# A decoder step on one core: a third key buffer, key products first, convolution sums in PSUM

## The diff under test

Six things change together. (1) A third key buffer, `kv2`, lies in the part of the gates' tile that is written from unit 29 on; before, the same place holds x and a table, so its first gather waits for these to be read, and ScalarE's `take` of unit 29 waits for the sum of key 5, the last in that buffer. `KV_AT` says anew behind which low half a gather stands. (2) VectorE does all key products and sums before the first tap and the first logits. (3) The sums of the taps lie in PSUM (`taps_at`): channels 0 and 1 in bank 2, channel 2 in bank 3; channels 0 and 1 run in turn, channel 2 by itself between the steps of the selection. (4) Heads stand later, with exponentials and scale in tables of their own; values of head 0 wait for channel 2. (5) The value sums stand one behind another (`SUMS`), the first after unit 41; the first two value gathers stand behind low halves 31 and 34. The products for the new token move from VectorE to GpSimd, and the queries' low halves are made straight from PSUM, without the tile `qnat`. (6) Three sets of state copies move in SP's line from the projection to behind the third and fourth feed-forward loads.

```diff
+        kv.append(sb("kv2", [P, ROWS * MW], at=gates_at + 8 * T * 4))
...
+        SLOT = [0, 1, 2, 0, 1, 2, 0, 1] + [0] + [1, 0] * 4
...
-        CHAIN = 34
-
...
+        SCORES_AT = {32: 0, 36: 1, 41: 2}
+        EXP_AT = {34: 0, 38: 1, 42: 2}
+        SCALE_AT = {35: 0, 39: 1, 43: 2}
+        TURN_AT = {36: 0, 40: 1, 44: 2}
+        VALUES_AT = {38: 0, 42: 1, 44: 2}
+        CHAIN = 32
+        SUMS = ["m0", "m1", "d"] + [f"m{n}" for n in range(2, NS)]
+        SUMS_AT = {41: (0,), 42: (1,), 43: (2,), 44: (3,)}
+
+
+        KV_AT = {1: 0, 3: 1, 10: 2, 12: 3, 15: 4, 18: 5, 20: 6, 23: 7, 28: 8, 31: 9, 34: 10}
...
+        def taps_at(c):
+
+            return ps[:, 3, 0:SEQ] if c == 2 else ps[:, 2, c * SEQ:(c + 1) * SEQ]
...
-                if c in (6, 8):
-                    copy_state(c // 2 - 3)
-                if c == 9:
-                    for src, dst in ((state[0][0], state[0][2]), (state[0][1], state[0][3])):
...
+                if s == 2:
+                    for src, dst in ((state[0][0], state[0][2]), (state[0][1], state[0][3])):
+                        a = src.rearrange("l n w h e -> (l n) (w h e)")[:, P:P * P]
+                        b = dst.rearrange("l n w h e -> (l n) (w h e)")[:, 0:(P - 1) * P]
+                        sp.dma_start(b, a).then_inc(copied, 16)
+                    copy_state(0)
+            copy_state(1)
...
-                if 2 <= s <= IT_V + 1:
+                if s == 2:
+                    pool.wait_ge(bias_made, 2)
+                    pool.wait_ge(rows_out, 16)
+                    pool.wait_ge(x_turned, KD)
+                elif 3 <= s <= 7:
+                    pool.wait_ge(kred_done, s - 2)
+                elif 8 <= s <= IT_V + 1:
                     pool.wait_ge(kred_done, s - 1)
...
+                if u in KV_AT:
+                    load_kv(KV_AT[u])
+                if u == U_G + 6:
+                    new_products()
...
+            def sums(i):
+
+                if i == 0:
+                    pe.wait_ge(exp_done, 3)
+                    pe.wait_ge(padded, 3)
+                else:
+                    pe.wait_ge(vo_ready, i)
+                if SUMS[i] == "d":
+                    values_dilated()
+                else:
+                    values_moba(int(SUMS[i][1:]))
...
+                else:
+                    pe.wait_ge(conv_step[2], TAPS)
 
...
-                    values_dilated()
-                if j == CHAIN + 8:
+                    scores(SCORES_AT[j])
+                for i in SUMS_AT.get(j, ()):
+                    if i:
+                        turn_sums(i - 1)
+                    sums(i)
+
+            scores(3)
+            for i in range(4, len(SUMS)):
+                turn_sums(i - 1)
+                sums(i)
+                if i == 4:
+                    conv_mean()
...
+                if j == U_G + 8:
+                    sc.wait_ge(kred_done, 6)
...
 
-            def taps(lo, hi):
+            def taps(cs, lo, hi):
                 w = param[:, POFF["conv_w"][0]:POFF["conv_w"][1]].rearrange("p (c k) -> p c k", c=KC)
                 for k in range(lo, hi):
-                    for c in range(KC):
-                        src, acc = uext[:, c, k:k + SEQ], ca[:, c, 0:SEQ]
+                    for c in cs:
+                        src, acc = uext[:, c, k:k + SEQ], taps_at(c)
                         if k == 0:
                             v.wait_ge(u_ready, KC + 1)
                             v.wait_ge(padded, 1)
+                            v.wait_ge(nat_evac, N_U)
                             v.tensor_scalar(acc, src, w[:, c, 0:1], par("conv_b", c), ALU.mult, ALU.add
-                                            ).then_inc(conv_step, 1)
+                                            ).then_inc(conv_step[c], 1)
                         else:
-
-                            v.wait_ge(conv_step, KC * (k - 1) + c + 1)
-                            v.scalar_tensor_tensor(acc, src, w[:, c, k:k + 1], acc, ALU.mult, ALU.add
-                                                   ).then_inc(conv_step, 1)
+                            v.wait_ge(conv_step[c], k)
+                            v.scalar_tensor_tensor(ca[:, c, 0:SEQ] if k == TAPS - 1 else acc, src, w[:, c, k:k + 1], acc,
+                                                   ALU.mult, ALU.add).then_inc(conv_step[c], 1)
...
+            query_low(7)
             score_cache(3)
             norm_heads(7)
             norm_heads(8)
             sum_heads(3)
             norm_heads(9)
-            query_low(1)
+            query_low(8)
             score_cache(4)
             sum_heads(4)
             score_cache(5)
-            taps(0, 13)
-            prompt_logits(0)
             sum_heads(5)
-            new_products()
             score_cache(6)
-            prompt_probs(0)
             sum_heads(6)
             score_cache(7)
+            sum_heads(7)
+            taps((0, 1), 0, 4)
+            score_state()
+            prompt_logits(0)
+            sample_logits()
+            taps((2,), 0, 6)
+            select_blocks()
+            taps((2,), 6, 11)
+            selection_row()
+            prompt_probs(0)
+            taps((2,), 11, 16)
+            sample_maxima()
+            taps((2,), 16, 26)
+            spread_maxima()
+            taps((2,), 26, TAPS)
             prompt_logits(1)
-            sum_heads(7)
+            subtract_maxima()
+            taps((0, 1), 4, 8)
             prompt_probs(1)
-            score_state()
-            sample_logits()
-            select_blocks()
-            selection_row()
-            sample_maxima()
-            spread_maxima()
-            subtract_maxima()
-            taps(13, 19)
             sample_sums()
-            taps(19, 21)
-            sample_denominators()
+            taps((0, 1), 8, 14)
             prompt_logits(2)
-            taps(21, 27)
+            taps((0, 1), 14, 20)
             prompt_probs(2)
-            taps(27, TAPS)
+            taps((0, 1), 20, TAPS)
             sample_taps()
             prompt_logits(3)
             conv_center()
+            sample_denominators()
+            prompt_probs(3)
             outputs_dilated()
-            prompt_probs(3)
             conv_scale()
             conv_swish()
             outputs_moba()
```

More of the change, by code:

```diff
@@ L281, in build_layer @@
         wo_in = [sem(f"wo_in{s}") for s in range(2)]
-        kv_in = [sem(f"kv_in{s}") for s in range(2)]
+        kv_in = [sem(f"kv_in{s}") for s in range(3)]
         e_in = [sem(f"e_in{s}") for s in range(2)]
@@ L389, in build_layer, with spread_bank @@
         block = ctx.enter_context(nc.Block())
+        def spread_bank(n):
+            half = n % 2 * MW if n < NS else 0
+            return ps[:, SPREAD_BANK[n], half:half + (MW if n < NS else 384)]
+        def taps_at(c):
+            return ps[:, 3, 0:SEQ] if c == 2 else ps[:, 2, c * SEQ:(c + 1) * SEQ]
         def square(q):
@@ L635, in _ @@
                     gate_prompt(u - U_G - 2)
-                for s, at in enumerate(KV_AT):
-                    if at == u:
-                        load_kv(s + 2)
+                if u == NU - 1:
+                    for s in range(IT_V + 2, ITEMS):
+                        load_kv(s)
         @block.tensor
@@ L727, in natural @@
                     pe.wait_ge(x_copied, KD)
+                elif i > 3 and NAT[i - 2][0] == "q":
+                    pe.wait_ge(q_split, sum(x[0] == "q" for x in NAT[:i - 1]))
                 elif i > 3:
-                    pe.wait_ge(nat_evac, i - 1)
+                    pe.wait_ge(nat_evac, sum(x[0] != "q" for x in NAT[:i - 1]))
                 if kind in "qk":
@@ L815, in values_dilated @@
                 ins.then_inc(pvd_done, 1)
[L817 to L822 removed]
             def values_moba(n):
                 it = IT_V + n
[L827 to L829 removed]
+                pe.wait_ge(kv_in[SLOT[it]], kv_arrived[it])
+                vv = kv[SLOT[it]][:, :].rearrange("p (r c) -> p r c", c=MW)
                 for r in range(ROWS):
@@ L835, in values_moba, with turn_sums @@
                 ins.then_inc(pvm_done, 1)
-            def turn_moba(n):
-                pe.wait_ge(vo_ready, n + 2)
-                for t in range(2):
-                    ins = pe.matmul(ps[:, 7, t * 32 + 4 * n:t * 32 + 4 * n + 4], vo[:, t * P:(t + 1) * P], cst("pick4"),
-                                    start=True, stop=True)
+            def sums(i):
[8 more added lines that the diff above has]
+                    values_moba(int(SUMS[i][1:]))
+            def turn_sums(i):
+                pe.wait_ge(vo_ready, i + 1)
+                for half in range(2):
+                    if SUMS[i] == "d":
+                        at, width, pick = 64 + 16 * half, 16, "pick16"
+                    else:
+                        at, width, pick = half * 32 + 4 * int(SUMS[i][1:]), MH, "pick4"
+                    ins = pe.matmul(ps[:, 7, at:at + width], vo[:, half * P:(half + 1) * P], cst(pick), start=True, stop=True)
                 ins.then_inc(vt_done, 1)
```

(19 more changed lines are left out.)

253 lines of the change are left out of this document (102 added, 151 removed).

## The computation

```python
h = _rmsnorm(x, norm_g)
z = h @ w_in                      # conv a, b | dilated q, k, v | MoBA q, k, v | 3 gates
u = a * jax.nn.sigmoid(b)
...
br_conv = silu(layernorm(depthwise_conv(u_ext, 31 taps) + conv_b)) @ w_conv_out
br_dil  = combine(3 groups of windowed attention, 4 heads x 32) @ w_dil_out
br_moba = (block-sparse attention, 4 heads x 64) @ w_moba_out
x = x + (sum over branches of sigmoid(gate) * branch) @ w_out
x = x + jnp.square(jax.nn.relu(_rmsnorm(x, g) @ w1)) @ w2
```

## Where the time went without the edit

| | us |
|---|---|
| median of 3 runs | 536.91 (535.6 to 538.85) |
| profiled execution | 536.93 |
| its span, first to last instruction | 535.0 |
| TensorE busy in it | 483.2 (90%) |
| VectorE busy | 341.2 (64%) |
| ScalarE busy | 231.9 (43%) |
| GpSimd busy | 158.9 (30%) |
| mean granted clock of TensorE | 0.944 |

### One profiled run, no edit

How to read it: one execution, slowest core, us unless ns; L and a number is a source line. 1 busy time by engine, 2 the same in 40 slices (tenths; PEclk the granted TensorE clock), 3 DMA queues, 4 the chain that set the end, 5 groups by cost and what they waited for, 6 DMA issues and landing times.

```text
span 535.0 us, 9294 instructions
## 1 busy us (share of the span) xinstructions
PE 483.2 (90%) x3673; PEld 443.1 (83%) x3673; DVE 341.2 (64%) x471; ACT 231.9 (43%) x425; POOL 158.9 (30%) x90
## 2 busy tenths in 40 slices
PE   3999778799858979979976999999999999999997
PEld 1988577799748869958754889899999999999997
DVE  3136547589999784798541687787777774434440
ACT  6553245245236434405165526555445443333430
POOL 2871543887457625702210507100000000000000
PEclk9998799899788979979897899999999999999999
DMA  9983849699865847717887528269899989698900
GB/s 276 365 331 115 317 153 373 230 384 397 284 242 184 274 158 263 247 41 288 318 322 267 183 59 256 62 183 342 255 336 332 251 298 289 222 263 304 291 10 20
DMA packets 86235, 130.91 MB, mean 245 GB/s; under 512 B 2806, under 2 KB 82076, under 8 KB 83620
## 3 DMA queue, kind: packets, MB, share of 16 engines
q1 hardware_dynamic: 82669, 93.99, 54.8%
q0 software_dynamic: 2992, 35.98, 17.6%
q10 hardware_dynamic: 543, 0.51, 0.3%
HBM read 128.09 MB, written 24.74 MB: 286 GB/s over the span
## 4 chain that ended last, share of the span: by engine, by line
PE 71%; DVE 18%; ACT 4%; issue 3%; POOL 3%; DMA 1%; SPq 0%; ACTq 0%; DVEq 0%
PE ps L1015 35%; PE ps L684 7%; PE ps L685 6%; PE ps L686 6%; DVE ca L1454 5%; DVE sm L1427 5%; DVE kv L1423 2%; PE ps L832 2%; PE ps L924 2%; PE ps L893 2%; POOL rawlo L615 2%; PE ps L919 1%; PE ps L651 1%; ACT logits L1217 1%; DVE q L1414 1%
## 5 line engine op out<-in xcount | busy, mean ns | idle before, releaser
L684 PE MATMUL ps<-acts,whi 128*128 128x264 f32 x424 | 132.1, 311 | 19.5 <-POOL rawlo L615 11.9
L615 POOL TENSOR_TENSOR rawlo<-raw,whi 128x1024 fp32r<-128x1024 f32 x48 | 119.5, 2505 | 72.5 <-ACT whi L1103 72.3
L685 PE MATMUL ps<-acts,whi 128*128 128x264 f32 x424 | 127.0, 299 | 0.0
L686 PE MATMUL ps<-acts,rawlo 128*128 128x264 f32 x384 | 115.2, 300 | 0.0
L684 PEld LDWEIGHTS ps<-acts,whi 128*128 128x128 f32 x424 | 86.9, 205 | 27.1 <-POOL rawlo L615 13.8
L1730 DVE TENSOR_TENSOR ws<-fraw,ws 128x1024 fp32r<-128x1024 f32 x64 | 78.2, 1221 | 40.2 <-ACT ws L1309 40.1
L1015 PE MATMUL ps<-as,ws 128*128 128x264 f32 x768 | 94.7, 284 | 0.0
L1015 PEld LDWEIGHTS ps<-as,ws 128*128 128x128 f32 x768 | 93.3, 188 | 0.2
L1015 PE MATMUL ps<-hs,ws 128*128 128x264 f32 x768 | 93.1, 283 | 0.0
L1015 PEld LDWEIGHTS ps<-hs,ws 128*128 128x128 f32 x768 | 92.9, 188 | 0.1
L685 PEld LDWEIGHTS ps<-acts,whi 128*128 128x128 f32 x424 | 87.1, 205 | 0.0
(11 more groups left out here) (241 smaller groups left out, 541.0 us busy)
## 6 DMA issues: line engine op xcount, KB each, us to landing
fraw<-in_w_ff SPq DMA_DIRECT2D x32, 1024.0 KB, 8.1
raw<-in_w_in SPq DMA_DIRECT2D x14, 1536.0 KB, 10.3
out_dk_s<-in_state_dil_k SPq DMA_DIRECT2D x8, 1023.5 KB
out_dv_s<-in_state_dil_v SPq DMA_DIRECT2D x8, 1023.5 KB
ebias<-bias_rows SPq DMA_DIRECT2D x4, 512.0 KB, 7.4
out_dk_s<-in_state_dil_k SPq DMA_DIRECT2D x8, 255.5 KB
out_dv_s<-in_state_dil_v SPq DMA_DIRECT2D x8, 255.5 KB
raw<-in_w_in SPq DMA_DIRECT2D x3, 512.0 KB, 8.5
```

The lines of the kernel that those rows point to most:

```text
L615: pool.tensor_tensor(raw_unit(u, True), raw_unit(u), whi[u % WR][:, :, :].bitcast(F32), ALU.subtract).then_inc(wlo_ready, 1)
L684: pe.matmul(out, hi, acts[0][:, k], start=k == 0, stop=False)
L685: pe.matmul(out, hi, acts[1][:, k], start=False, stop=False)
L686: return pe.matmul(out, lo, acts[0][:, k], start=False, stop=k == KD - 1)
```

## Measured

Change in run time: -6.8%.

| | before | changed |
|---|---|---|
| median, us | 537.0 (535.6 to 538.85, 4 runs) | 501.59 (496.72 to 502.55, 4 runs) |
| ratio, 95% interval | | 0.9321 [0.9252, 0.9389] |
| profiled execution, its span | 536.93, 535.0 | 500.63, 498.6 |
| TensorE busy, mean granted clock | 483.2, 0.944 | 468.1, 0.976 |

The change is faster by 35 us, 6.8%. The forecast was 503 with a range of 490 to 522.

What follows compares the result with a forecast made beforehand. TensorE bound the kernel, starving before 292.65 us behind GpSimd's waits for VectorE's key sums. Branches at 256.5 gain 36.1 us, less 2.4 is 33.7: 536.93 - 33.7 = 503 us, range 490 to 522.

Steps and rivals of the forecast that it cites:

- Gathers: Key stage: gather 2 behind unit 10's low half, about 60 us; GpSimd waits under 5 us in all for key sums.
- Keys: VectorE's key products and sums: key 4 starts at 96 us, last key sum ends at 131, not 188.7.
- Taps: Convolution on VectorE: 0.40 us each for paired channels, 0.52 for the lone channel, 41 us in all.
- To the logits of head 3: TensorE: scores of head 0 end at 145.6 us; 81 us of work and waits later, scores of head 3 at 226.
- Tail: Centring at 231.4 us, 25 us to branches at 256.5; last value gather lands at 250.5, nearly setting this end.
- Copies: 6.1 MB of state copies moved between first feed-forward weights: costed at nothing, with 6.7 MB of transfer room free.
- The 2.4 us taken off for the lower clock level: TensorE in the new order: one unit at the lower level deducted, taking the gain from 36.1 to 33.7 us.
- Sums in PSUM: VectorE's convolution: 8.6 us of wait in the first three operations saved; GpSimd's low halves stay near 2.4 us.
- Key gathers bound by transfers: Rival, 60 to 116 us: transfers run at 300 GB/s, so gathers come late; +7, 510 us; chance 0.10.
- Weights late: Rival, feed-forward stage: moved state copies delay the weights of units 8 to 11; +8, 511 us; chance 0.09.
- Starvation stays: Rival, key stage: GpSimd still reaches gathers before their sums, 45.9 us of waits return; 528 us; chance 0.04.
- Slower: Rival, VectorE 143 to 226: taps with PSUM sums stall; gain gone at 0.9 us a tap, 545 at 1.0; chance 0.03.

Runs made afterwards that it cites:

- e2: The changed kernel with two key buffers instead of three, gathers 2 to 7 each waiting for one key sum more: 524.47 us.
- e4: The changed kernel with 40 of its 93 taps put between the sum of key 5 and the product of key 6: 528.01 us.
- e11: The changed kernel with two key buffers and the gathers of keys 4 to 7, state keys and value 0 1 to 4 units later: 507.2 us.
- e7: The changed kernel with head 3's scores and the convolution's mean and variance earlier, plus a third value buffer; output weights await two sums fewer: 495.04 us.
- e10: The changed kernel with the convolution's sums in SBUF and all three channels in turn: 511.08 us.
- e1: The changed kernel with the convolution's sums back in SBUF, all else as it is: 521.65 us, ratio 0.9637.
- e3: The changed kernel with the 6.1 MB of state copies back between the weights of the projection: 511.78 us.

## Review

### Why the prediction was right, step by step

- **Gathers.** Predicted: gather 2 at about 60 us, waits for key sums under 5 us in all. Measured 61.29 us and 5.4 us, a little more. e2, e4 and e11 show, for the new order, that this wait with the low halves behind it is what holds the key stage.
- **Keys.** Predicted: key 4 starts at 96, the last sum ends at 131. Measured 97.63 and 132.85, without a gap between. The 1.6 to 1.9 us are TensorE's, which reached unit 19 that much later.
- **Taps.** Predicted 0.40 in pairs and 0.52 alone, 41 us in all. Measured 0.39 to 0.40 and 0.52, 37.3 + 1.4 us and 1.6 for the first of each channel: 40.3. The estimate from the Trainium skill, 6 us more for sums in PSUM (VectorE: DVE Perf Modes, section on the TRN2 errata), does not show: the median is 484 ns with the sum in PSUM, 476 in SBUF.
- **To the logits of head 3.** Predicted 145.6 for the scores of head 0 and 226 for those of head 3. The logits behind them start at 146.77 and 226.06. This is in part luck, since two misses cancel. Reckoned were 8.6 us of waits for VectorE and 3.2 for copies of probabilities, 11.8 in all; TensorE's idle time from 145 to 226 us is 81.00 - 73.06 = 7.9 (routing 2.3 against 2.6, selection 2.0 against 1.1, probabilities of head 1 1.7 against 3.3, of head 0 none against 1.6, the copies 2.0 against 3.2). What was too much there went to the clock: behind these waits it stood at 0.66 from 160 to 165 us and at 0.72 from 170 to 176 (rows below), which by my estimate cost 4.63 x 0.34 + 6.00 x 0.28 = 3.3 us.
- **Tail.** Predicted: centring 231.4, last gather landed 250.5, branches 256.5. Measured 231.61, 250.35 and 256.27. The sentence that the gathers "nearly set this end too" was right, and e7 turned it into 6.6 us.
- **Copies.** Costed at nothing behind the branches, and that held: 498.6 - 256.27 = 242.3 us remain, as carried over (242.35).
- **The 2.4 us taken off for the lower clock level.** The lower level did cost about that, by the estimate of 3.3 us above, but the waits reckoned too long had already paid for it, so branches start at 256.27 us and not at 256.5 + 2.4. The runs spread over 496.72 to 502.55 with clocks of 0.990 to 0.975. The sum missed the median by 1.4 us.

Two stretches of the changed kernel with the clock below its upper level, columns as in the earlier trace rows:

```profile
160.00:165.00 5.00, 4.63 (x25) 4.57 (x25) 4.68 (x14) 4.02 (x10) 2.38 (x1) 0.66 0.85 305
...
170.00:176.00 6.00, 6.00 (x33) 5.36 (x32) 2.78 (x6) 0.09 (x1) 0.00 (x0) 0.72 0.00 0
```

Two terms were mis-sized, though the sum was right. *Sums in PSUM:* I credited 8.6 us, VectorE's wait in the first three taps, and for the later taps named only a low half that came late. With three channels in turn that is about the size: e10 loses 9.5 us, 8.4 of them by the logits of head 0. With the pair and the lone channel that the change has, sums in SBUF would have cost 17 to 20 us, and VectorE would have paid (e1). *Copies:* I named their absence from the key stage only as an argument against a rival and gave it no price. It is worth 10 us there (e3). Neither error shows in the sum, because the forecast built the new order at full speed instead of adding up what each part saves. That both parts were needed for this order is what the experiments add.

Rivals. *Key gathers bound by transfers* came near: 106 to 131 us ran at a share of 1.00, and with 6.1 MB more the stage breaks (e3). *Weights late* did not happen. *Starvation stays* is e2, at 524.47 where 528 was given. *Slower* needed a tap of 0.9 us; none with its sum in PSUM took over 0.55.

### What to carry to other kernels

When an engine issues transfers in line with work that others wait for, place each issue where its buffer is already free; a few places in the line were worth 16 to 17 us here and the third buffer itself 6 to 10. Parts of one change can be worth nothing or less one at a time: the order lost 4.5 us without the buffer, the banks and the free transfers that it leans on, and the copies brought 10 us or nothing, as the keys stood. So forecast a rearrangement by building its timeline from durations, stage by stage, and test each part by undoing it in the finished kernel.
